# Attention of a two-layer diffusion backbone: one flat loop over all score tiles, and the transposed norm tiles evacuated by two engines

## The chip, the cores and the metric

The kernel runs on all 8 cores of one Trainium2 chip. Each core executes the same program on its own data: core pair 2b, 2b+1 works on sample b, and each core of the pair owns half of its 4096 latent tokens. The cores don't talk to each other. The metric is the device time of the slowest core, in microseconds (us).

## The reference, cut to what matters

```python
def even_layer(...):                      # layer 0; layer 1 is a Conformer convolution module
    h  = modulate(rms_norm(x, norm_g), sh, sc)          # adaLN shift and scale
    hc = modulate(rms_norm(ctx, norm_g), csh, csc)
    ...                                                  # one projection: gMLP u, v, gate; q, k, v; gate
    ob = blocked_diff_attention(q, k_all, v_all, lam)    # 8 heads, 4096 + 256 keys
    y = concat(chunk_gmlp(...) * silu(ag), diff_head_out(ob, ...) * silu(bg))
    return x + gt * (y @ w_out)

def diff_attend(q, k, v, lam):            # q, k carry two maps of 64 dims, v has 128 dims
    s = einsum('mbhqd,mbhkd->mbhqk', q, k) * (64 ** -0.5)
    p = softmax(s, axis=-1)
    p = p[0] - lam * p[1]
    return einsum('bhqk,bhkd->bhqd', p, v)
def diff_head_out(o, onorm_g, lambda_init):
    return rms_norm(o, onorm_g) * (1.0 - lambda_init)
```

## The kernel before

The program is a list of phases with a barrier between them: modulation vectors; norm and projections of the context half and then of the own half (`xprep`, `proj_phase`); the gMLP mix; attention (`attn_phase`); the output projection; `xprep` again for layer 1; projection, gate and convolution of layer 1; its layer norm; its output projection. Every engine has one queue in program order. `P.op` records for each tile buffer (`Buf`) its last writer and its readers, and adds semaphore waits from them: an instruction that writes a buffer waits for the last writer and for all readers since, one that reads waits for the last writer. A buffer is a name, not a region: two instructions that write different parts of one `Buf` are ordered one after the other.

**xprep** (L435 to L486, called three times, each for 17 token tiles of 128). Tiles go in groups of four (the last group has one). Per tile DVE squares and sums (L451), ACT takes the root (L454), DVE the reciprocal (L456), and ACT scales into `xn4` (L458). Per group there follow 16 column blocks c. PE transposes the group's tiles of block c into PSUM bank `c % 2` (L478), and DVE evacuates the bank with the modulation's scale and shift into `hT` (L482). All of `hT` is one `Buf`, `b_hT`. In the one group that holds latent and context tiles each block takes two evacuations, of 384 and 128 columns.

**attn_phase.** A block is one head (8) times one query tile of `FT` (four of 512 queries, the fifth of 128): 40 blocks. In a block, 34 key tiles kt run. Per key tile PE makes a pair of score matmuls, one for each map (L781, L783, 64 rows each), into one of two two-bank tiles `pp[si]`; ACT takes the exponential of both at once into one of three `pT` (L799); PE does four matmuls on it: the two value products into banks 4 and 5 (L807, L808) and the two column sums into bank 6 (L809, L811). In the code's order the pair of kt + 2 stands behind the exponential of kt and ahead of kt's value matmuls; the first two pairs of a block stand at its start.

At a block's end DVE copies banks 4 and 5 to `o1`, `o2` (L818, L820) and ACT copies the sums in bank 6 to `zs` (L822). The buffers `b_o[0]`, `b_o[1]` and `b_z` stand for the three banks, and the next block's first L807 writes all three. Then `lazy_step(7)` does one item of the modulation work that layer 0's gate and layer 1 need: at block ends 0 to 3 and 5 to 16 it is 64 small matmuls (L363) with two DVE additions (L368); at 4 and 18 it is a gate build (a chain of DVE, PE and ACT, L382 to L389); at 17 two DVE instructions; after that nothing. The rest of the block's normalization waits in `pend` in three stages, run after kt = 4, 7 and 10 of the next block: `stage_a` inverts the sums (DVE L827, 64 x 512) and broadcasts the first one (PE L829, DVE L832); `stage_b` does the second (L836, L839), combines (L841) and squares on ACT (L844); `stage_c` is the head norm and the gate (L848 to L857, with a square root on ACT at L851, ahead of and behind which the activation table is loaded). Block ends are counted from 0; qi is the query tile.

## Time and profile before

| | before |
|---|---|
| median of the 2 runs shown | 6877.7 us (6868.07 to 6887.34) |
| profiled execution, slowest core | 6492.69 us (span 6491.1 us) |
| spans of the eight cores | 6452.9 to 6491.1 us |
| mean granted TensorE clock, each core | 0.845 to 0.848 |
| PE, ACT, DVE busy | 74%, 36%, 25% of the span |
| attention, from 2104 to 4318 us of the span | 2214 us |
| the three xprep phases, at 165, 696 and 4640 us | 166, 146 and 160 us |

The rows further down are of core 3, the slowest. A busy time is the union of an engine's instructions; the idle time in brackets in a timeline is that just ahead of the row's first instruction, with what ended it. Matmul ends are modelled, so distances between starts are the better measure on PE.

### The profile page before, as it was taken

The page shows a single profiled execution, that of the slowest core. Times are in us where ns is not written, and L with a number is a line of the kernel's source. Part 1 is how long each engine was busy: PE and PEld are TensorE (multiplying, and loading weights), DVE is VectorE, ACT ScalarE, POOL GpSimd, SP SyncE. Part 2 cuts the span into 40 slices and gives each one's busy share as a digit, 9 for nine tenths or more (in the row PEclk, how much of TensorE's full clock was granted, in tenths as well). Part 3 has the DMA queues.
Part 4 walks back from the last instruction along what each step waited for, and adds up shares of the span by engine and source line. Part 5 has one row for each costly group of instructions (what it writes and reads, how often), then busy time and mean ns, then how long its engine had stood idle before and what let it go on. Part 6 is the DMA issues. An engine that isn't in the chain of part 4 may idle for free.

```text
span 6491.1 us, 70505 instructions; the slowest of 8 cores (6452.9 to 6491.1 us)
## 1 busy us (share of the span) xinstructions
PE 4798.1 (74%) x24322; PEld 1897.9 (29%) x24322; DVE 1596.0 (25%) x2500; ACT 2318.1 (36%) x2891; POOL 277.9 (4%) x232
## 2 busy tenths in 40 slices
PE   0268368789871878888788888849649999999349
PEld 0133133334430222222222122214324444444114
DVE  0532432230023111121211211113432211111453
ACT  0232233331150646566566666730122222222210
POOL 0000000000000000000000000000001111111000
PEclk9988678899985868787788888869769999999669
DMA  8352343443304222312000000036432222221256
GB/s 117 111 127 83 118 110 95 103 111 77 69 25 119 38 41 49 64 29 49 1 25 25 1 25 1 4 72 178 153 62 40 39 40 39 47 43 34 96 158 171
DMA packets 351750, 452.30 MB, mean 70 GB/s; under 512 B 149425, under 2 KB 258226, under 8 KB 339762
## 3 DMA queue, kind: packets, MB, share of 16 engines
q0 software_dynamic: 202272, 130.03, 14.6%
q1 hardware_dynamic: 130130, 283.16, 13.7%
q10 hardware_dynamic: 19008, 34.61, 1.4%
q8 instruction: 209, 3.42, 0.2%
q14 instruction: 131, 1.07, 0.1%
HBM read 473.44 MB, written 104.33 MB: 89 GB/s over the span
## 4 chain that ended last, share of the span: by engine, by line
PE 67%; DMA 12%; DVE 8%; ACT 7%; issue 5%; SPq 0%; DVEq 0%; ACTq 0%; POOL 0%; POOLq 0%
PE pp L1000 10%; PE pp L552 8%; PE pp L1033 7%; PE pp L910 7%; PE pp L807 7%; PE pp L781 7%; PE pp L809 7%; PE pp L617 5%; PE pp L808 5%; DMA arena<-rope_cos 2%; DMA arena<-e_w_in 2%; DVE arena L451 2%; ACT arena L799 2%; ACT arena L458 2%; DMA arena<-rope_sin 1%
## 5 line engine op out<-in xcount | busy, mean ns | idle before, releaser
L799 ACT ACTIVATE arena<-pp 128x1024 bf16<-128x1024 f32 (+1 forms) x1360 | 1200.5, 895 | 372.4 <-PE pp L783 368.9
L781 PE MATMUL pp<-arena 64*128 64x512 bf16 (+1 forms) x1360 | 534.2, 398 | 389.5 <-ACT arena L799 333.9
L552 PE MATMUL pp<-arena 128*128 128x512 bf16 (+1 forms) x3840 | 771.9, 363 | 63.4 <-DMA arena<-e_w_in 63.4
L1000 PE MATMUL pp<-arena 128*128 128x512 bf16 (+1 forms) x3584 | 695.5, 357 | 28.6 <-DMA arena<-o_w_in 28.6
L910 PE MATMUL pp<-arena 128*128 128x512 bf16 x2112 | 459.3, 381 | 262.9 <-DMA arena<-o_w_out 177.2
L807 PE MATMUL pp<-arena 128*128 128x512 bf16 (+1 forms) x1360 | 542.7, 399 | 13.5 <-PE pp L811 12.4
L808 PE MATMUL pp<-arena 128*128 128x512 bf16 (+1 forms) x1360 | 543.6, 400 | 0.0
L809 PE MATMUL pp<-arena 128*32 128x512 bf16 (+1 forms) x1360 | 538.1, 396 | 0.0
L783 PE MATMUL pp<-arena 64*128 64x512 bf16 (+1 forms) x1360 | 537.5, 400 | 0.0
L811 PE MATMUL pp<-arena 128*32 128x512 bf16 (+1 forms) x1360 | 537.0, 395 | 0.0
L1033 PE MATMUL pp<-arena 128*128 128x512 bf16 x1984 | 466.1, 399 | 79.8 <-DVE arena L1021 79.8
L552 PEld LDWEIGHTS pp<-arena 128*128 128x128 bf16 x3840 | 363.3, 103 | 457.1 <-issue 123.7
L1000 PEld LDWEIGHTS pp<-arena 128*128 128x128 bf16 x3584 | 330.7, 98 | 395.8 <-issue 30.6
L617 PE MATMUL pp<-arena 128*128 128x512 bf16 x1632 | 367.7, 390 | 32.2 <-DMA arena<-e_w_in 32.2
L478 PE MATMUL pp<-arena 128*128 128x128 bf16 x816 | 122.9, 298 | 357.5 <-ACT arena L458 275.4
L910 PEld LDWEIGHTS pp<-arena 128*128 128x128 bf16 x2112 | 207.2, 98 | 515.4 <-issue 268.6
L781 PEld LDWEIGHTS pp<-arena 64*128 64x128 bf16 x1360 | 126.7, 95 | 751.9 <-issue 724.7
L809 PEld LDWEIGHTS pp<-arena 128*32 128x32 bf16 x1360 | 129.7, 95 | 592.0 <-issue 590.5
L1033 PEld LDWEIGHTS pp<-arena 128*128 128x128 bf16 x1984 | 199.4, 101 | 341.3 <-issue 128.6
L818 DVE COPY arena<-pp 128x512 f32<-128x512 f32 (+1 forms) x40 | 24.5, 612 | 1055.8 <-PE pp L811 918.4
L1008 DVE TENSOR_TENSOR arena<-pp,arena 128x512 bf16<-128x512 f32 x64 | 44.4, 694 | 906.6 <-ACT arena L1004 906.6
L454 ACT ACTIVATE arena<-arena 128x1 f32<-128x1 f32 x51 | 15.0, 294 | 612.9 <-DMA arena<-X_s 332.0
(128 smaller groups left out, 4168.6 us busy)
## 6 DMA issues: line engine op xcount, KB each, us to landing
arena<-e_w_in POOLq DMA_DIRECT2D x18, 2048.0 KB, 16.9
arena<-xc SPq DMA_DIRECT2D x34, 1024.0 KB, 5.0
arena<-e_ada_w POOLq DMA_DIRECT2D x12, 2048.0 KB, 23.6
arena<-rope_cos SPq DMA_DIRECT2D x96, 256.0 KB, 3.2
arena<-rope_sin SPq DMA_DIRECT2D x96, 256.0 KB, 2.8
arena<-o_ada_w POOLq DMA_DIRECT2D x12, 2048.0 KB, 14.1
arena<-o_w_in POOLq DMA_DIRECT2D x48, 512.0 KB, 6.7
arena<-xc SPq DMA_DIRECT2D x68, 256.0 KB, 3.6
```

The lines of the kernel that those rows point to most:

```text
L552: ins = e.matmul(bank(pk)[:, 0:n], lhsT=wt[:, c, hh * 128:(hh + 1) * 128], rhs=hT[:, c, t0:t0 + n], start=(c == 0), stop=(c == 15))
L617: ins = e.matmul(bank(pk), lhsT=hT[:, c, t * 128:(t + 1) * 128], rhs=wt[:, c, :], start=(c == 0), stop=(c == 15))
L781: e.matmul(pp[si][:, 0, 0:n], lhsT=kT[i][0:64, kt * 128:(kt + 1) * 128], rhs=qT[i][0:64, t0:t0 + n], start=True, stop=True)
L783: return e.matmul(pp[si][:, 1, 0:n], lhsT=kT[i][64:128, kt * 128:(kt + 1) * 128], rhs=qT[i][64:128, t0:t0 + n], start=True, stop=True)
L799: P.op("act", lambda e, si=si, pi=pi, n=n: e.activation(out=pT[pi][:, :, 0:n], in_=pp[si][:, :, 0:n], func=AF.Exp, scale=0.125), reads=[b_ ...
L807: e.matmul(bank(4)[:, 0:n], lhsT=vh[i][:, kt, :], rhs=pT[pi][:, 0, 0:n], start=st, stop=sp_)
L808: e.matmul(bank(5)[:, 0:n], lhsT=vh[i][:, kt, :], rhs=pT[pi][:, 1, 0:n], start=st, stop=sp_)
L809: e.matmul(bank(6)[0:32, 0:n], lhsT=onesb[:, 0:32], rhs=pT[pi][:, 0, 0:n], start=st, stop=sp_, tile_position=(0, 0))
L811: return e.matmul(bank(6)[32:64, 0:n], lhsT=onesb[:, 0:32], rhs=pT[pi][:, 1, 0:n], start=st, stop=sp_, tile_position=(0, 32))
L910: ins = e.matmul(bank(pk), lhsT=hT[:, c, t * 128:(t + 1) * 128], rhs=wt[:, c, :], start=(c == 0), stop=(c == 15))
L1000: ins = e.matmul(bank(pk)[:, 0:n], lhsT=wt[:, c, k3 * 128:(k3 + 1) * 128], rhs=hT[:, c, t0:t0 + n], start=(c == 0), stop=(c == 15))
L1033: ins = e.matmul(bank(pk), lhsT=dg[:, tap, :], rhs=glub[gi][:, j4 * 512 + tap:j4 * 512 + tap + 512], start=(tap == 0), stop=(tap == 30))
```

## The change

In attention the two nested loops over blocks and the loop over key tiles become one loop over a list `its` of all 1360 (head, query tile, key tile). `issue_s(j + 2)` stands where the pair of kt + 2 stood, but runs on over block ends: the first two pairs of the next block are now issued ahead of the last two groups of value matmuls of this one. The block's end is the function `epilogue`. In it the copy of bank 6 on ACT and the inversion of `zs` in `stage_a` are gone; one DVE reciprocal reads bank 6 and writes `zs`, behind the two copies and ahead of `lazy_step`. Stages b and c are as before.

In `xprep` the transposes rotate over four banks rather than two, and odd blocks c are evacuated by ACT (`Identity` with the scale and the shift as operands of one column) in place of DVE.

```diff
-                pk = c % 2
+                pk = c % 4
...
                 for (v, tt0, ntt) in runs:
-                    P.op("dve", lambda e, ...: e.tensor_scalar(
-                        out=hT[:, c, ...], in0=bank(pk)..., scalar1=Gp[l][:, v, c:c + 1],
-                        scalar2=mT[l][:, v, c:c + 1], op0=ALU.mult, op1=ALU.add),
-                        reads=[pbuf[pk], b_mod], writes=[b_hT])
+                    if c % 2 == 0:
+                        P.op("dve", lambda e, ...: e.tensor_scalar(... the same ...),
+                            reads=[pbuf[pk], b_mod], writes=[b_hT])
+                    else:
+                        P.op("act", lambda e, ...: e.activation(
+                            out=hT[:, c, ...], in_=bank(pk)..., func=AF.Identity,
+                            scale=Gp[l][:, v, c:c + 1], bias=mT[l][:, v, c:c + 1]),
+                            reads=[pbuf[pk], b_mod], writes=[b_hT])
...
+        its = [(hd, qi, kt) for hd in range(8) for qi in range(len(FT)) for kt in range(34)]
...
+        def epilogue(hd, qi):
...
+            P.op("dve", lambda e: e.tensor_copy(out=o1[:, 0:n], in_=bank(4)[:, 0:n]), reads=[b_o[0]], writes=[b_o1])
+            P.op("dve", lambda e: e.tensor_copy(out=o2[:, 0:n], in_=bank(5)[:, 0:n]), reads=[b_o[1]], writes=[b_o2])
+            P.op("dve", lambda e: e.reciprocal(out=zs[0:64, 0:n], in_=bank(6)[0:64, 0:n]), reads=[b_z], writes=[b_zs])
+            lazy_step(7)
...
-                issue_s(0)
-                issue_s(1)
-                for kt in range(34):
...
-                    if kt + 2 < 34:
-                        issue_s(kt + 2)
...
-                P.op("act", lambda e, n=n: e.activation(out=zs[0:64, 0:n], in_=bank(6)[0:64, 0:n], func=AF.Copy),
-                     reads=[b_z], writes=[b_zs])
-                lazy_step(7)
-                def stage_a(n=n):
-                    P.op("dve", lambda e: e.reciprocal(out=zs[0:64, 0:n], in_=zs[0:64, 0:n]),
-                         reads=[b_zs], writes=[b_zs])
...
         load_head(0)
+        issue_s(0)
+        issue_s(1)
+        for j, (hd, qi, kt) in enumerate(its):
...
+            if j + 2 < len(its):
+                issue_s(j + 2)
...
+            P.op("pe", pv, reads=[b_pT[pi], b_in[i], b_const], writes=[b_o[0], b_o[1], b_z])
...
+            if kt == 33:
+                epilogue(hd, qi)
```

PE's queue around the end of block 21, before: the last group of value matmuls (L807 to L811), three score pairs (L781, L783), and the next block's first value matmul, the second L807. c_dve, c_act and c_pe are the semaphores that the three engines raise.

```order
L807 MATMUL pp<-arena 128x512 [waits c_act,c_pe]
L808 MATMUL pp<-arena 128x512
L809 MATMUL pp<-arena 32x512
L811 MATMUL pp<-arena 32x512
L781 MATMUL pp<-arena 128x512
L783 MATMUL pp<-arena 128x512
L781 MATMUL pp<-arena 128x512
L783 MATMUL pp<-arena 128x512
L781 MATMUL pp<-arena 128x512 [waits c_pe,c_act]
L783 MATMUL pp<-arena 128x512
L807 MATMUL pp<-arena 128x512 [waits c_dve]
L808 MATMUL pp<-arena 128x512
```

The same place in the changed kernel, where the score pair is L794, L796 and the value group L859 to L863: from the last matmuls of the next-to-last group on.

```order
L861 MATMUL pp<-arena 32x512
L863 MATMUL pp<-arena 32x512
L794 MATMUL pp<-arena 128x512 [waits c_act]
L796 MATMUL pp<-arena 128x512
L859 MATMUL pp<-arena 128x512 [waits c_pe]
L860 MATMUL pp<-arena 128x512
L861 MATMUL pp<-arena 32x512
L863 MATMUL pp<-arena 32x512
L794 MATMUL pp<-arena 128x512 [waits c_act]
L796 MATMUL pp<-arena 128x512
L859 MATMUL pp<-arena 128x512 [waits c_dve,c_pe]
L860 MATMUL pp<-arena 128x512
```

Two of the three score pairs have moved up: between the last group and the next block's first L859 one is left (the first lies above the rows shown, ahead of the next-to-last group). The first L859 still waits for DVE.

DVE's queue at the same block end, before: the end of the block-before's stage c, the two copies, the inversion of `zs` behind its wait for ACT's copy, and stage a.

```order
L855 TENSOR_TENSOR arena<-arena 128x512 [waits c_dve]
L857 SCALAR_TENSOR_TENSOR arena<-arena 128x512 [waits c_dve,d_sp_7,d_sp_3]
L818 COPY arena<-pp 128x512 [waits c_pe,c_dve]
L820 COPY arena<-pp 128x512
L827 RECIPROCAL arena<-arena 64x512 [waits c_act]
L832 TENSOR_TENSOR arena<-arena,pp 128x512 [waits c_dve,c_pe]
```

And in the changed kernel, where the copies are L803, L804 and the reciprocal is L805:

```order
L832 TENSOR_TENSOR arena<-arena 128x512 [waits c_dve]
L834 SCALAR_TENSOR_TENSOR arena<-arena 128x512 [waits c_dve,d_sp_7,d_sp_3]
L803 COPY arena<-pp 128x512 [waits c_pe,c_dve]
L804 COPY arena<-pp 128x512
L805 RECIPROCAL arena<-pp 64x512
L811 TENSOR_TENSOR arena<-arena,pp 128x512 [waits c_dve,c_pe]
```

The reciprocal stands at the same place; its source is now PSUM (pp) in place of SBUF (arena), and it no longer waits for ACT.

DVE's queue in xprep, around the evacuations of the first group, before:

```order
L456 RECIPROCAL arena<-arena 128x1 [waits c_act]
L482 TENSOR_SCALAR arena<-pp,arena 128x512 [waits c_pe]
L482 TENSOR_SCALAR arena<-pp,arena 128x512 [waits c_pe,c_dve] x15
L451 SCALAR_TENSOR_TENSOR arena<-arena 128x2048 [waits d_sp_1,c_act]
L456 RECIPROCAL arena<-arena 128x1 [waits c_act]
```

And in the changed kernel (DVE's evacuation is L483):

```order
L456 RECIPROCAL arena<-arena 128x1 [waits c_act]
L483 TENSOR_SCALAR arena<-pp,arena 128x512 [waits c_pe]
L483 TENSOR_SCALAR arena<-pp,arena 128x512 [waits c_pe,c_act] x7
L451 SCALAR_TENSOR_TENSOR arena<-arena 128x2048 [waits d_sp_1,c_dve]
L456 RECIPROCAL arena<-arena 128x1 [waits c_act]
```

Fifteen of sixteen evacuations that waited for PE and for DVE's own last write have become seven that wait for PE and for ACT. ACT's queue at that place in the changed kernel, with its evacuation L489:

```order
L458 ACTIVATE arena<-arena 128x2048 [waits d_sp_0,c_dve,c_act]
L489 ACTIVATE arena<-pp,arena 128x512 [waits c_pe,c_dve] x8
L454 ACTIVATE arena<-arena 128x1 [waits c_dve]
L458 ACTIVATE arena<-arena 128x2048 [waits d_sp_1,c_dve]
L454 ACTIVATE arena<-arena 128x1 [waits c_dve]
```

These eight wait for PE and for DVE; they stand between the group's last scaling (L458) and the next group's first root (L454).

## Rows read from the trace of the kernel before

**Rows 1.** The page: the span, and the costliest groups of attention (busy, mean ns; idle, releaser).

```profile
span 6491.1 us, 70505 instructions; the slowest of 8 cores (6452.9 to 6491.1 us)
...
L799 ACT ACTIVATE arena<-pp 128x1024 bf16<-128x1024 f32 (+1 forms) x1360 | 1200.5, 895 | 372.4 <-PE pp L783 368.9
L781 PE MATMUL pp<-arena 64*128 64x512 bf16 (+1 forms) x1360 | 534.2, 398 | 389.5 <-ACT arena L799 333.9
```

**Rows 2.** Attention: length, busy us of PE, PEld, DVE, ACT, POOL, granted clock, DMA share, GB/s.

```profile
2104.00:4318.00 2214.00, 1824.37 (x9448) 508.10 (x9448) 412.79 (x426) 1371.12 (x1568) 16.27 (x15) 0.81 0.13 27
```

**Rows 3.** PE timeline, end of block 21 (nothing lazy): start us, us, row [idle before].

```profile
3363.69 0.38 PE L807 MATMUL pp<-arena 128*128 128x512 bf16 x1 [0.15 <-PE pp L811]
...
3366.35 0.37 PE L781 MATMUL pp<-arena 64*128 64x512 bf16 x1 [1.21 <-ACT arena L799]
...
3366.68 0.39 PE L807 MATMUL pp<-arena 128*128 128x512 bf16 x1
...
3367.86 0.39 PE L807 MATMUL pp<-arena 128*128 128x512 bf16 x1
```

**Rows 4.** DVE timeline at that block end.

```profile
3364.79 0.69 DVE L818 COPY arena<-pp 128x512 f32<-128x512 f32 x1 [26.80 <-PE pp L811]
3365.39 0.68 DVE L820 COPY arena<-pp 128x512 f32<-128x512 f32 x1
3365.99 3.33 DVE L827 RECIPROCAL arena<-arena 64x512 f32<-64x512 f32 x1
```

**Rows 5.** ACT timeline at that block end.

```profile
3364.71 0.59 ACT L822 ACTIVATE arena<-pp 64x512 f32<-64x512 f32 x1 [1.92 <-PE pp L811]
```

**Rows 6.** PE timeline, end of block 0 (with lazy matmuls).

```profile
2149.44 1.85 PE L363 MATMUL pp<-arena 128*128 128x2 bf16 x64
...
2153.49 0.61 PE L807 MATMUL pp<-arena 128*128 128x512 bf16 x1
...
2155.53 0.61 PE L807 MATMUL pp<-arena 128*128 128x512 bf16 x1
```

**Rows 7.** DVE timeline at the end of block 0.

```profile
2150.23 0.68 DVE L820 COPY arena<-pp 128x512 f32<-128x512 f32 x1
...
2151.78 3.35 DVE L827 RECIPROCAL arena<-arena 64x512 f32<-64x512 f32 x1
```

**Rows 8.** PE timeline, end of block 23 (512 to 128 queries).

```profile
3478.91 0.22 PE L807 MATMUL pp<-arena 128*128 128x128 bf16 x1 [0.28 <-DVE arena L820]
```

**Rows 9.** PE timeline, end of block 24 (128 to 512 queries).

```profile
3518.19 0.61 PE L807 MATMUL pp<-arena 128*128 128x512 bf16 x1
```

**Rows 10.** DVE timeline at the end of block 24.

```profile
3516.37 0.93 DVE L827 RECIPROCAL arena<-arena 64x128 f32<-64x128 f32 x1
```

**Rows 11.** PE timeline, block 22 at stage b, after an idle stretch.

```profile
3381.42 0.42 PE L781 MATMUL pp<-arena 64*128 64x512 bf16 x1 [3.43 <-ACT arena L799]
...
3381.81 0.61 PE L807 MATMUL pp<-arena 128*128 128x512 bf16 x1
...
3383.85 0.61 PE L807 MATMUL pp<-arena 128*128 128x512 bf16 x1
...
3385.55 0.39 PE L807 MATMUL pp<-arena 128*128 128x512 bf16 x1
```

**Rows 12.** DVE timeline, xprep, the last evacuations of the first group.

```profile
204.59 1.20 DVE L482 TENSOR_SCALAR arena<-pp,arena 128x512 bf16<-128x512 bf16 x2 [0.36 <-PE pp L478]
206.14 1.20 DVE L482 TENSOR_SCALAR arena<-pp,arena 128x512 bf16<-128x512 bf16 x2 [0.36 <-PE pp L478]
207.26 2.28 DVE L451 SCALAR_TENSOR_TENSOR arena<-arena 128x2048 bf16<-128x2048 f32 x1
```

**Rows 13.** PE timeline, xprep, transposes of two blocks c.

```profile
202.26 1.24 PE L478 MATMUL pp<-arena 128*128 128x128 bf16 x8 [0.32 <-DVE arena L482]
```

**Rows 14.** Groups by shape, ACT: busy us, mean ns; idle before.

```profile
L583 ACT ACTIVATE arena<-pp,arena 128x512 bf16<-128x512 f32 x96 | 64.4, 671 | 97.0 <-PE pp L552 97.0
...
L1037 ACT ACTIVATE arena<-pp,arena 128x512 f32<-128x512 f32 x64 | 44.0, 688 | 420.6 <-PE pp L1033 420.6
```

More of the change, by code:

```diff
@@ L481, in xprep @@
                 for (v, tt0, ntt) in runs:
[L482 to L486 removed]
+                    if c % 2 == 0:
+                        P.op("dve", lambda e, c=c, pk=pk, tt0=tt0, ntt=ntt, t0=tl[0], v=v, l=l: e.tensor_scalar(
+                            out=hT[:, c, (t0 + tt0) * 128:(t0 + tt0 + ntt) * 128],
+                            in0=bank(pk)[:, 0:256].bitcast(BF16)[:, tt0 * 128:(tt0 + ntt) * 128],
+                            scalar1=Gp[l][:, v, c:c + 1], scalar2=mT[l][:, v, c:c + 1], op0=ALU.mult, op1=ALU.add),
+                            reads=[pbuf[pk], b_mod], writes=[b_hT])
+                    else:
+                        P.op("act", lambda e, c=c, pk=pk, tt0=tt0, ntt=ntt, t0=tl[0], v=v, l=l: e.activation(
+                            out=hT[:, c, (t0 + tt0) * 128:(t0 + tt0 + ntt) * 128],
+                            in_=bank(pk)[:, 0:256].bitcast(BF16)[:, tt0 * 128:(tt0 + ntt) * 128],
+                            func=AF.Identity, scale=Gp[l][:, v, c:c + 1], bias=mT[l][:, v, c:c + 1]),
+                            reads=[pbuf[pk], b_mod], writes=[b_hT])
     def dram_tile_src(src_d, base_tile, src_bufs=None):
@@ L773, in flush_one, with issue_s, f @@
                 pend.pop(0)()
+        its = [(hd, qi, kt) for hd in range(8) for qi in range(len(FT)) for kt in range(34)]
+        sis = {}
+        def issue_s(j):
+            hd, qi, kt = its[j]
+            i = hd % 2
+            t0, n = FT[qi]
+            si = sctr[0] % 2
+            sctr[0] += 1
+            sis[j] = si
+            def f(e):
+                e.matmul(pp[si][:, 0, 0:n], lhsT=kT[i][0:64, kt * 128:(kt + 1) * 128],
+                         rhs=qT[i][0:64, t0:t0 + n], start=True, stop=True)
+                return e.matmul(pp[si][:, 1, 0:n], lhsT=kT[i][64:128, kt * 128:(kt + 1) * 128],
+                                rhs=qT[i][64:128, t0:t0 + n], start=True, stop=True)
+            P.op("pe", f, reads=[b_in[i]], writes=[b_s[si]])
@@ new lines, in attn_phase, with pv @@
+            t0, n = FT[qi]
+            si = sis[j]
+            pi = pctr[0] % 3
+            pctr[0] += 1
+            P.op("act", lambda e, si=si, pi=pi, n=n: e.activation(
+                out=pT[pi][:, :, 0:n], in_=pp[si][:, :, 0:n], func=AF.Exp, scale=0.125),
+                reads=[b_s[si]], writes=[b_pT[pi]])
+            if j + 2 < len(its):
+                issue_s(j + 2)
+            def pv(e, kt=kt, pi=pi, i=i, n=n):
+                st, sp_ = (kt == 0), (kt == 33)
+                e.matmul(bank(4)[:, 0:n], lhsT=vh[i][:, kt, :], rhs=pT[pi][:, 0, 0:n], start=st, stop=sp_)
+                e.matmul(bank(5)[:, 0:n], lhsT=vh[i][:, kt, :], rhs=pT[pi][:, 1, 0:n], start=st, stop=sp_)
+                e.matmul(bank(6)[0:32, 0:n], lhsT=onesb[:, 0:32], rhs=pT[pi][:, 0, 0:n], start=st, stop=sp_,
+                         tile_position=(0, 0))
+                return e.matmul(bank(6)[32:64, 0:n], lhsT=onesb[:, 0:32], rhs=pT[pi][:, 1, 0:n], start=st,
+                                stop=sp_, tile_position=(0, 32))
@@ L864, in attn_phase @@
+            P.op("pe", pv, reads=[b_pT[pi], b_in[i], b_const], writes=[b_o[0], b_o[1], b_z])
+            if kt in (4, 7, 10):
+                flush_one()
+            if kt == 11 and qi == 0 and hd + 1 < 8:
+                load_head(hd + 1)
+            if kt == 33:
+                epilogue(hd, qi)
         while pend:
```

108 lines of the change are left out of this document (33 added, 75 removed).

## The prediction, made before the changed kernel ran

> **What bounds the kernel now.** I read the page first, then the engines by stretch, then timelines of single block ends. The page has a span of 6491.1 us, of which attention, the longest phase, takes 2214 us with PE busy for 1824 of them at a mean granted clock of 0.81 [rows 1, 2]. So PE sets the pace there and loses time in two ways: it stands still, 389.5 us ahead of the score matmuls alone, nearly all of it waiting for ACT's exponentials [rows 1], and it runs below full clock. Within a block at full clock a key tile takes 1.18 us on PE (3366.68 to 3367.86, [rows 3]). The timeline of a block end shows the standing still that the change aims at: two score pairs go out, PE waits 1.21 us for the first exponential, makes the third pair, and starts the next block's first value matmul at 3366.68 [rows 3].
>
> What else runs at that moment is what decides this case. DVE copies bank 4 at 3364.79 and bank 5 at 3365.39, and starts the reciprocal at 3365.99; it takes 3.33 us and ends at 3369.32 [rows 4]. Before, it reads `zs`, which ACT filled in 0.59 us from 3364.71 [rows 5]. So bank 6 was free at 3365.30, and nobody waited for the reciprocal.
>
> **The change, part by part.**
>
> *Score pairs moved ahead.* The work is the same; two pairs move from behind the last value groups to between them. A pair costs PE 0.33 us (3366.35 to 3366.68), and fills a hole of 0.15 us that PE has between two value groups without a pair [rows 3]: two pairs delay the last value group by about 2 x 0.18, say 0.3 us, at most 0.66. In return the 1.21 us of waiting is gone, if nothing else holds the next value matmul.
>
> *The reciprocal on bank 6.* Something else does. The first value matmul of a block writes banks 4, 5 and 6, and bank 6 is now read by the DVE reciprocal that stands behind both copies. Queued behind that matmul on PE are the score pair of kt + 3 and everything after it, and ACT has by then only the exponentials of the pairs already issued. I take the reciprocal's duration over from SBUF to PSUM: the copies' 0.69 us [rows 4] show no rate that a 3.33 us instruction would notice, since it spends several times their time on the same columns. Its bounds are 2.0 and 4.0 us. ACT's copy, 0.59 us in an idle stretch [rows 5], saves nothing.
>
> - Block ends from 512 to 512 queries with nothing lazy, 13 of 39. The value matmul starts at 3369.32 plus 0.05 in place of 3366.68: 2.7 us. With the tail's 0.3 it is 3.0. PE stands idle for about 4.5 us, from the end of the one remaining pair (issued at once) to 3369.4. After an idle stretch of 3.43 us the trace shows value groups 2.04 and 1.70 us apart (3381.81, 3383.85, 3385.55, [rows 11]) in place of 1.18, that is PE at the lower of its two clocks, 1.2 GHz for 2.4, and 1.4 us lost; the first groups behind the block end shown are 1.18 apart [rows 3]. I take 1.8 us, between 0 and 2.6 (three groups at 0.87). Together 13 x 4.8 = 62 us.
> - The same with lazy matmuls, 11 ends. At block 0 the second copy starts at 2150.23, so the reciprocal would start 0.60 later and end at 2154.18 [rows 4, 7]; the value matmul was at 2153.49 [rows 6]. With the tail 1.0 us each. The clock is already low there (2153.49 to 2155.53, 2.04 us), so no more: 11 us.
> - From 512 to 128 queries, 8 ends. Without lazy work (4): the value matmul was at 3478.91, released by the second copy [rows 8]; a reciprocal of 3.33 us started 0.1 before that copy's end holds it for 3.1 us, with the tail 3.4: 14 us. With lazy matmuls (3), whose 1.85 us [rows 6] hide part: 2.0 each, 6 us. At the two gate builds the chain's DVE work stands behind the reciprocal, 3.3 us at one and 0.93 us at the other, which is short [rows 10]: 4 us.
> - From 128 to 512 queries, 6 further ends. The short reciprocal ends at 3517.30, the value matmul was at 3518.19 [rows 9, 10]: it isn't held, the waiting for the exponential goes and two wide pairs at low clock come into the tail. Nearly even, -1 us in all (bounds -8 and +3).
>
> Attention: 62 + 11 + 14 + 6 + 4 - 1 = +96 us. Stages b and c are untouched.
>
> *Split evacuation in xprep.* Before, two blocks c take 1.55 us (204.59 to 206.14): two evacuations of 0.55 us, 0.10 us between them, and a wait of 0.36 us for PE, which had only two banks [rows 12]. Four banks end the wait for PE, since eight transposes take 1.24 us at most [rows 13]. But each evacuation writes `b_hT`, so ACT's waits for DVE's and the reverse. ACT's instruction isn't in the trace: with a column operand for the scale 0.671 us, one for the bias adds 0.10 (0.688 against the plain 0.59) [rows 5, 14], so about 0.77 us; bounds 0.60 and 0.90. Two blocks then take 0.55 + 0.77 + 2 x 0.10 = 1.52 us, the same as before. What is left: DVE's next squares (2.28 us from 207.26, [rows 12]) start while ACT still makes the last evacuation, 0.85 us earlier in 12 groups. With the few hundredths per pair -12 us in the three phases (bounds -30 and +12).
>
> On this the Trainium skill speaks for the change: PSUM — Partial Sum Buffer, Specifications (TRN2), says that ScalarE and VectorE can read PSUM in parallel at full bandwidth as long as they use different banks. The banks differ here, so by the page the two streams would overlap; the trace of before has no two such evacuations at once, so it neither agrees nor differs; by this rule the time would be that of the second rival below.
>
> *Sum.* 96 - 12 = +84 us on the profiled execution's 6492.7 us, to 6577, or +1.3%. That execution is 385 us faster than the median of the runs shown; no row says where those spend it. The parts of the sum are stalls of fixed length and few clock losses, so I carry it over in microseconds: 6877.7 + 84 = 6962 us.
>
> **The rivals.**
>
> - *The stall isn't there, and the kernel gets faster.* The place is the same: the first value matmul of a block. If the reciprocal from PSUM took under some 0.35 us (3366.68 less 3365.99, less the tail), block ends with nothing lazy would gain, and those with lazy work would below some 2.3 us. Without the stall the 14 ends with lazy matmuls gain about 1.6 us of waiting and 1.5 us of low clock each, 43 us, the others some 5, xprep 12: 6818 us. Against it: 3.33 us for 512 columns and 0.93 for 128 [rows 4, 10].
> - *The two evacuation streams overlap.* Then PE's transposes bound two blocks at 1.24 us: 12 groups x (8 x 0.31 + 0.85) = -40 us in place of -12, 6934 us. Against it stand the waits in the order rows.
> - *The clock costs more.* The low clock after the stall lasts until stage a, five more groups at 0.87 us in 24 blocks: +104 us, 7066 us. For it: attention runs at 0.81 already [rows 2]. Against it: at block 22 the third group's matmul is back at 0.39 us in place of 0.61 [rows 11].
> - *The timed runs feel the stall less.* If TensorE is slower in them, the wait for the first exponential was longer before, and less clock is left to lose: half of the clock term and 0.8 us less at each of 28 ends, +50 us, 6928 us.
>
> **How the numbers follow.** A change of under 2%, 138 us, is about what a measurement of this kernel can't tell from none. Chances: the forecast 0.64, the weaker stall 0.12, overlapping evacuations 0.08, the larger clock loss 0.10, no stall 0.06. The range leaves out the last two in the main: 6905 to 7025 us, which also takes in a reciprocal of 4.0 us (25 ends x 0.7 = +17) or 2.0 us (-35). Slower by over 2% comes from the larger clock loss, 0.10; faster by over 2% would need more than the no-stall case gives, 0.02; within 2%, 0.88. The sign is surer than the size: slower than before at about 0.9.
>
> **What would show it.** At the block ends of the changed kernel PE's L859 should be released by DVE L805, some 5 us after the last group's last matmul at ends to which no gate belongs, and its two successors should be 2.0 and 1.7 us apart. L794's waits for ACT should shrink and give way to about 100 us of idle time ahead of L859. The reciprocal at L805 should take 3.3 us. In xprep L483 and L489 should alternate without overlap at about 1.5 us a pair, L489 taking 0.77 us. The prediction is wrong if the reciprocal is much shorter, if the exponentials or stages b and c move, or if evacuations overlap.

## The result, and the profile after

The changed kernel is slower than the one before by 1.5%: the ratio of its time to the time before is 1.0151, with a 95% interval of 1.0124 to 1.0179. Its median of 11 runs is 6756.0 us beside 6874.5 us for the 10 runs of before that were made with it; both medians mix in executions in which whole dies were slowed, whatever the kernel, and the ratio and every comparison below leave these out. The profiled execution took 6584.4 us, where the one of before took 6492.7. Over the cores, the median span rose from 6474.9 to 6569.7 us, by 94.8. The forecast was +84.

| median over the cores, us | before | after | difference |
|---|---|---|---|
| the three xprep phases together | 454.9 | 440.2 | −14.7 |
| attention, first exponential's start to the last one's end | 2196.0 | 2302.9 | +106.9 |
| all else | 3824.0 | 3826.6 | +2.6 |

The page of the changed kernel has the span and the groups that answer to [rows 1]; columns are busy us, mean ns of one, then idle us of the engine ahead of the group and what ended it:

```profile
span 6582.8 us, 70270 instructions; the slowest of 8 cores (6553.4 to 6582.8 us)
...
L851 ACT ACTIVATE arena<-pp 128x1024 bf16<-128x1024 f32 (+1 forms) x1360 | 1205.8, 894 | 560.5 <-PE pp L796 557.6
L794 PE MATMUL pp<-arena 64*128 64x512 bf16 (+1 forms) x1360 | 552.4, 406 | 349.6 <-ACT arena L851 296.5
L859 PE MATMUL pp<-arena 128*128 128x512 bf16 (+1 forms) x1360 | 552.6, 406 | 125.7 <-DVE arena L805 80.1
```

PE's idle time ahead of the score matmuls fell by 40 us, from 389.5 to 349.6. Ahead of L859, the value matmul, it is now 125.7 us, 80.1 of them put down to L805, the reciprocal. ACT waited 560.5 us for scores instead of 372.4: the held value matmul holds up the exponentials too, while elsewhere PE still waits for them (296.5 us).

The same stretch as [rows 2], shifted by the change in length (length, busy us of PE, PEld, DVE, ACT, POOL, granted clock, DMA share, GB/s):

```profile
2090.00:4410.00 2320.00, 1853.41 (x9448) 509.30 (x9448) 408.49 (x423) 1355.27 (x1526) 15.98 (x14) 0.78 0.13 26
```

The matmuls are as many as before, 9448. They took 29 us more at a clock of 0.78 instead of 0.81, and the rest of the extra length is idle.

The end of block 21, which [rows 3] show for before, looks like this on PE in the changed kernel (start us, duration, row, and in brackets the idle time ahead with what ended it):

```profile
3389.16 0.39 PE L863 MATMUL pp<-arena 128*32 128x512 bf16 x1
3389.49 0.39 PE L794 MATMUL pp<-arena 64*128 64x512 bf16 x1
...
3394.53 0.58 PE L859 MATMUL pp<-arena 128*128 128x512 bf16 x1 [4.65 <-DVE arena L805]
...
3396.55 0.61 PE L859 MATMUL pp<-arena 128*128 128x512 bf16 x1
...
3398.60 0.52 PE L859 MATMUL pp<-arena 128*128 128x512 bf16 x1
...
3399.91 0.39 PE L859 MATMUL pp<-arena 128*128 128x512 bf16 x1
```

DVE at that block end:

```profile
3389.73 0.69 DVE L803 COPY arena<-pp 128x512 f32<-128x512 f32 x1 [26.52 <-PE pp L863]
3390.34 0.68 DVE L804 COPY arena<-pp 128x512 f32<-128x512 f32 x1
3390.94 3.34 DVE L805 RECIPROCAL arena<-pp 64x512 f32<-64x512 f32 x1
```

And ACT:

```profile
3387.66 1.02 ACT L851 ACTIVATE arena<-pp 128x1024 bf16<-128x1024 f32 x1 [0.16 <-PE pp L796]
...
3390.03 1.02 ACT L851 ACTIVATE arena<-pp 128x1024 bf16<-128x1024 f32 x1 [0.16 <-PE pp L796]
...
3396.78 1.02 ACT L851 ACTIVATE arena<-pp 128x1024 bf16<-128x1024 f32 x1 [5.72 <-PE pp L796]
```

The score pairs are there early: the new block's first exponential starts at 3387.66 and ends at 3388.68, before the last value matmuls of the old block start (3389.16); the row at 3390.03 is the third. But bank 6 is being read until 3394.28 (3390.94 + 3.34), and 0.25 us later the value matmul goes. Its successors are 2.02 and 2.05 us apart, then 1.31: PE has fallen from 2.4 to 1.2 GHz (the granted clock is 1.00 up to the block end, 0.50 from 3395 to 3398 and 1.00 again from 3399). ACT's 5.72 us of idle time shows the score pair that is queued behind the held value matmul.

In xprep the last blocks c of the first group look like this on all engines (the place of [rows 12]):

```profile
204.99 0.78 ACT L489 ACTIVATE arena<-pp,arena 128x512 bf16<-128x512 bf16 x1 [0.75 <-DVE arena L483]
205.88 0.54 DVE L483 TENSOR_SCALAR arena<-pp,arena 128x512 bf16<-128x512 bf16 x1 [0.98 <-ACT arena L489]
206.34 2.28 DVE L451 SCALAR_TENSOR_TENSOR arena<-arena 128x2048 bf16<-128x2048 f32 x1
206.51 0.78 ACT L489 ACTIVATE arena<-pp,arena 128x512 bf16<-128x512 bf16 x1 [0.74 <-DVE arena L483]
```

Each evacuation is released by the other engine's: two engines take turns, 1.52 us a pair (204.99 to 206.51), and nothing overlaps but the next squares at 206.34, which start ahead of ACT's last evacuation.

### The profile page after: what moved, and what is told of

Its sections match the earlier page's. It is cut to its first block, busy times and chain, and to the rows that moved or that the text cites. A ratio compares the mean times of both kernels' runs of the same rounds, so it can differ in the third digit from the quotient of the medians.

```text
span 6582.8 us, 70270 instructions; the slowest of 8 cores (6553.4 to 6582.8 us)
## 1 busy us (share of the span) xinstructions
PE 4824.5 (73%) x24322; PEld 1904.9 (29%) x24322; DVE 1531.0 (23%) x2372; ACT 2392.0 (36%) x2979; POOL 277.8 (4%) x232
## 4 chain that ended last, share of the span: by engine, by line
PE 65%; DMA 12%; DVE 9%; ACT 8%; issue 6%; SPq 0%; DVEq 0%; ACTq 0%; POOL 0%; POOLq 0%
PE pp L1008 10%; PE pp L559 7%; PE pp L1041 7%; PE pp L859 7%; PE pp L918 7%; PE pp L794 7%; PE pp L861 7%; PE pp L624 5%; PE pp L860 5%; DMA arena<-rope_cos 2%; DMA arena<-e_w_in 2%; DVE arena L451 2%; DMA arena<-rope_sin 2%; ACT arena L458 1%; DMA arena<-e_ada_w 1%
## 5 line engine op out<-in xcount | busy, mean ns | idle before, releaser
L851 ACT ACTIVATE arena<-pp 128x1024 bf16<-128x1024 f32 (+1 forms) x1360 | 1205.8, 894 | 560.5 <-PE pp L796 557.6
L794 PE MATMUL pp<-arena 64*128 64x512 bf16 (+1 forms) x1360 | 552.4, 406 | 349.6 <-ACT arena L851 296.5
L1008 PE MATMUL pp<-arena 128*128 128x512 bf16 (+1 forms) x3584 | 696.6, 357 | 26.8 <-DMA arena<-o_w_in 26.8
L859 PE MATMUL pp<-arena 128*128 128x512 bf16 (+1 forms) x1360 | 552.6, 406 | 125.7 <-DVE arena L805 80.1
L796 PE MATMUL pp<-arena 64*128 64x512 bf16 (+1 forms) x1360 | 555.1, 408 | 0.0
L863 PE MATMUL pp<-arena 128*32 128x512 bf16 (+1 forms) x1360 | 542.2, 399 | 0.0
L559 PEld LDWEIGHTS pp<-arena 128*128 128x128 bf16 x3840 | 365.5, 103 | 454.0 <-issue 118.6
L1008 PEld LDWEIGHTS pp<-arena 128*128 128x128 bf16 x3584 | 331.0, 98 | 394.8 <-issue 30.2
L918 PEld LDWEIGHTS pp<-arena 128*128 128x128 bf16 x2112 | 207.7, 98 | 513.0 <-issue 267.1
L794 PEld LDWEIGHTS pp<-arena 64*128 64x128 bf16 x1360 | 129.9, 96 | 716.6 <-issue 687.0
L1041 PEld LDWEIGHTS pp<-arena 128*128 128x128 bf16 x1984 | 199.8, 101 | 341.5 <-issue 129.6
L803 DVE COPY arena<-pp 128x512 f32<-128x512 f32 (+1 forms) x40 | 24.5, 611 | 1063.5 <-PE pp L863 957.3
L859 PEld LDWEIGHTS pp<-arena 128*128 128x128 bf16 x1360 | 134.0, 99 | 459.5 <-issue 429.0
```

Of the source, the lines that this page charges most:

```text
L559: ins = e.matmul(bank(pk)[:, 0:n], lhsT=wt[:, c, hh * 128:(hh + 1) * 128], rhs=hT[:, c, t0:t0 + n], start=(c == 0), stop=(c == 15))
L794: e.matmul(pp[si][:, 0, 0:n], lhsT=kT[i][0:64, kt * 128:(kt + 1) * 128], rhs=qT[i][0:64, t0:t0 + n], start=True, stop=True)
L796: return e.matmul(pp[si][:, 1, 0:n], lhsT=kT[i][64:128, kt * 128:(kt + 1) * 128], rhs=qT[i][64:128, t0:t0 + n], start=True, stop=True)
L851: P.op("act", lambda e, si=si, pi=pi, n=n: e.activation(out=pT[pi][:, :, 0:n], in_=pp[si][:, :, 0:n], func=AF.Exp, scale=0.125), reads=[b_ ...
L859: e.matmul(bank(4)[:, 0:n], lhsT=vh[i][:, kt, :], rhs=pT[pi][:, 0, 0:n], start=st, stop=sp_)
L863: return e.matmul(bank(6)[32:64, 0:n], lhsT=onesb[:, 0:32], rhs=pT[pi][:, 1, 0:n], start=st, stop=sp_, tile_position=(0, 32))
```

## The experiments

Three readings were to be separated: the stall behind the reciprocal (the forecast), the early pairs doing something by themselves, and the clock. Attention is again given as the median over the cores, from the first exponential's start to the last one's end: 2196.0 us before, 2302.9 after.

**Reciprocal alone.** The kernel before, with its nested loops, and the reciprocal reading bank 6:

```diff
-                P.op("act", lambda e, n=n: e.activation(out=zs[0:64, 0:n], in_=bank(6)[0:64, 0:n], func=AF.Copy),
+                P.op("dve", lambda e, n=n: e.reciprocal(out=zs[0:64, 0:n], in_=bank(6)[0:64, 0:n]),
                      reads=[b_z], writes=[b_zs])
```

> The kernel before with nested loops, and only the reciprocal moved onto bank 6 at the block's end. Theory: the same stall without any prefetch, attention 2296 us (2285 to 2305; the changed kernel's 2303 less the tail's 0.2 us in 32 blocks). Rival (the flat loop costs): attention stays at 2196 us.

Attention took 2304.3 us, the profiled execution 6597.7, xprep as before. Its PE rows at a block end with nothing lazy:

```profile
3397.35 0.37 PE L781 MATMUL pp<-arena 64*128 64x512 bf16 x1 [1.11 <-ACT arena L799]
...
3400.57 0.58 PE L807 MATMUL pp<-arena 128*128 128x512 bf16 x1 [2.83 <-DVE arena L822]
```

The wait for the exponential is back (1.11 us), and behind it PE stands for the reciprocal all the same (2.83). The reciprocal alone makes all of attention's loss, and with it there the early pairs are worth 1.4 us in 2303, less than the cores of one execution differ: they move a wait, since the value matmul goes when the reciprocal ends in either case.

**Reciprocal twice.** The changed kernel with L805 issued twice; the second writes the same values.

```diff
             P.op("dve", lambda e: e.reciprocal(out=zs[0:64, 0:n], in_=bank(6)[0:64, 0:n]), reads=[b_z], writes=[b_zs])
+            P.op("dve", lambda e: e.reciprocal(out=zs[0:64, 0:n], in_=bank(6)[0:64, 0:n]), reads=[b_z], writes=[b_zs])
```

> The changed kernel with the reciprocal of bank 6 made twice in a row, the same result. Theory with a clock loss that is already full: 32 ends longer by 3.34 us and nothing more, attention 2303 + 107 = 2410 us, 2400 to 2416. Rival (the clock loss grows with the idle stretch): one more slow group of 0.87 us in 24 blocks, 2431 us or more.

Attention took 2415.9 us. 32 ends of 512 queries x 3.34 us is 107, and the measured step is +113.0. The row at that block end:

```profile
3459.05 0.58 PE L860 MATMUL pp<-arena 128*128 128x512 bf16 x1 [8.11 <-DVE arena L806]
```

The idle time grew from 4.65 to 8.11 us, by one reciprocal and 0.12 us. 32 ends at 3.45 us make 110 of the 113, and the step stayed short of the 2431 or more of a clock that falls further or for longer: behind a stop of 4.65 us, a longer one costs little beyond its length.

**Reciprocal of 128 columns.** Only columns 0 to 127 of the 512 are inverted, the others of `zs` keep a constant, so most of the normalization is left out. A first run of it, 6933.5 us, gave nothing comparable; the numbers are of a second.

```diff
-            P.op("dve", lambda e: e.reciprocal(out=zs[0:64, 0:n], in_=bank(6)[0:64, 0:n]), reads=[b_z], writes=[b_zs])
+            P.op("dve", lambda e: e.reciprocal(out=zs[0:64, 0:128], in_=bank(6)[0:64, 0:128]), reads=[b_z], writes=[b_zs])
```

> The same kernel as e3_recip_128 again, since all cores of that run had stretches of a lower clock in which nothing can be compared: the changed kernel with a reciprocal over only 128 of bank 6's columns (the rest of the sums is left uninverted). Theory: attention 2205 us, 2183 to 2226, by 32 ends that are 2.4 us shorter and up to 24 slow starts that go. Rival (the order of the score pairs costs): 2303 us.

The ratio to before is 0.9968 (0.9934 to 1.0003), attention 2198.3 us. So the length of the read of bank 6 sets the loss: 2.4 us less at each of 32 ends took away 105 us at 77 us of stall; the rest, 28 us, is what PE got back in clock in the groups behind (on core 2 about 1.0 us at each of the 24 ends between blocks of 512). A stop remains, since the two copies ahead of the short reciprocal still hold bank 6. PE's rows at a block end:

```profile
3335.07 0.63 PE L861 MATMUL pp<-arena 128*128 128x512 bf16 x1 [2.63 <-DVE arena L806]
3336.71 0.61 PE L860 MATMUL pp<-arena 128*128 128x512 bf16 x1
```

**Bank 6 copied by ACT, as before, in the flat loop.**

```diff
-            P.op("dve", lambda e: e.reciprocal(out=zs[0:64, 0:n], in_=bank(6)[0:64, 0:n]), reads=[b_z], writes=[b_zs])
+            P.op("act", lambda e: e.activation(out=zs[0:64, 0:n], in_=bank(6)[0:64, 0:n], func=AF.Copy), reads=[b_z], writes=[b_zs])
...
             def stage_a():
+                P.op("dve", lambda e: e.reciprocal(out=zs[0:64, 0:n], in_=zs[0:64, 0:n]), reads=[b_zs], writes=[b_zs])
```

> The changed kernel with one part undone: bank 6 is copied to zs by ACT at the block's end and inverted in stage a, as in the kernel before; flat loop and split evacuation stay. Attention is told as the median over the cores of the time from the first exponential's start to the last one's end: 2196 us before, 2303 us in the changed kernel. Theory (the reciprocal on bank 6 is the stall): from the last L863 of a block to the next L859 some 2.4 us in place of 5.4 at ends with nothing lazy, 2.7 with lazy matmuls, and the first groups behind it back at 1.18 us; attention 2176 us (2160 to 2195), a profile of about 6457 us, so a little under the kernel before. Rival (issuing two score pairs early is itself what costs, through the tail and the clock): attention stays at 2290 us or more.

The ratio to before is 0.9992 (0.9946 to 1.0039). The loss of the changed kernel is gone, about 110 us against its fastest runs. But the 36 us expected below the kernel before aren't in the ratio: three runs took 6469.0 to 6474.8 us and one 6512.5, where before took 6485 to 6495. Attention as a whole can't be compared in this run's profile, but single block ends can. This one, with lazy matmuls, has a granted clock of 1.00 up to the end:

```profile
2434.02 0.59 ACT L805 ACTIVATE arena<-pp 64x512 f32<-64x512 f32 x1 [2.15 <-PE pp L864]
...
2434.51 3.90 ACT L852 ACTIVATE arena<-pp 128x1024 bf16<-128x1024 f32 x4
...
2435.66 0.37 PE L794 MATMUL pp<-arena 64*128 64x512 bf16 x1
```

ACT's copy stands in its queue ahead of the new block's first exponential and itself waits for the old block's last value matmul. So that exponential starts at 2434.51, though its scores were there before 2432, and PE's next pair and value matmul wait for it. From the last value matmuls to the first new one it is 2.46 us, as expected and as long as before at ends with nothing lazy: the early pairs bring nothing there. And the second and third groups behind run slow: the value groups are 1.18, 1.95 and 1.86 us apart, at a granted clock of 0.55 from 2437 to 2440. At ends with lazy matmuls the groups were slow before, too; at ends with nothing lazy, where none was [rows 3], this is a loss.

**Bank 6 copied by DVE behind its two copies, in the flat loop.** The same edit with `tensor_copy` on DVE in place of ACT's activation.

> The changed kernel with bank 6 copied by DVE as the third copy (0.69 us in place of 3.34) and inverted in stage a. Theory: from the last value matmul's start to the next block's first 2.7 us in place of 5.37 at the 32 long ends, and the clock kept behind most of the 24 ends between long blocks: 32 x 2.6 + 24 x 1.6 = 122 us less, attention 2180 us (2165 to 2205). Rival (only ACT's copy can free the bank in time, any third instruction on DVE stalls PE into the low clock): 2240 us or more.

The ratio is 0.9977 (0.9959 to 0.9996), 6477.0 to 6485.8 us; attention took 2196.6 us where 2180 was expected and 2205 was still within it. On core 2, the 13 ends from 512 to 512 queries with nothing lazy lost 20 us against before, the 11 with lazy work gained 24. PE's rows at one of the first kind:

```profile
3335.07 0.38 PE L860 MATMUL pp<-arena 128*128 128x512 bf16 x1 [1.99 <-DVE arena L805]
...
3336.78 0.61 PE L860 MATMUL pp<-arena 128*128 128x512 bf16 x1
...
3338.83 0.39 PE L860 MATMUL pp<-arena 128*128 128x512 bf16 x1
...
3340.01 0.39 PE L860 MATMUL pp<-arena 128*128 128x512 bf16 x1
```

The stop is 1.99 us and is followed by groups 1.71 and 2.05 us apart, then 1.18. Before, PE was split by a pair after 1.21 us and no slow group followed [rows 3]. Over the 13 ends such a stop costs 1.43 us of clock on average, where the expectation had the clock kept behind most ends. In the run with ACT's copy, 27 of the 37 ends between blocks of 512 that its trace has whole and at full clock lose about the same behind their 2.46 us, which likely took most of what it missed.

**Evacuations of xprep tracked apart.** DVE's and ACT's evacuations write disjoint blocks c of `hT`. They were given a buffer name each, so neither waits for the other; the rest is the changed kernel.

```diff
+        b_hd, b_ha = Buf("hT_dve"), Buf("hT_act")
...
-                            reads=[pbuf[pk], b_mod], writes=[b_hT])
+                            reads=[pbuf[pk], b_mod], writes=[b_hd])
...
-                            reads=[pbuf[pk], b_mod], writes=[b_hT])
+                            reads=[pbuf[pk], b_mod], writes=[b_ha])
```

> The changed kernel with one edit in xprep: DVE's evacuations record their writes to hT in one Buf and ACT's in another, so that neither waits for the other; the barrier behind xprep keeps the readers right. Times are medians over the cores, from the first squares (L451) of an xprep to its last transpose: 154.7, 150.7, 149.5 us before and 151.2, 145.6, 143.4 us in the changed kernel. Theory (the shared Buf serializes the two engines): two blocks c are then bound by ACT's 0.78 plus its 0.1 between two of its own, or by eight transposes, some 1.2 us in place of 1.52, so 8 x 0.3 = 2.4 us less in each of 4 groups and a little in the last: about 141, 135 and 133 us. Rival (the engines, or PSUM, are what limits, not the order): no change from 151, 146, 143.

The three phases took 126.4, 123.2 and 122.1 us: 371.7 in all, 83.2 less than before and 68.5 less than with the change. Only xprep is read from this execution (the version with both repairs, below, has the same 371.4). A group of four tiles:

```profile
222.51 6.36 PE L479 MATMUL pp<-arena 128*128 128x128 bf16 x60 [21.02 <-ACT arena L459]
223.62 6.96 ACT L490 ACTIVATE arena<-pp,arena 128x512 bf16<-128x512 bf16 x8 [1.46 <-PE pp L479]
...
224.98 0.55 DVE L484 TENSOR_SCALAR arena<-pp,arena 128x512 bf16<-128x512 bf16 x1 [0.31 <-PE pp L479]
```

ACT makes its eight evacuations without a gap in 6.96 us, 0.87 each, DVE its own beside them, and each waits only for PE. A group takes about 7.4 us in place of 12.2. The direction was right, the size was not: the expectation, like the rival of the forecast, had PE's transposes as the floor at 1.24 us for eight, from [rows 13]. That row holds a wait of about 0.27 us between its two blocks, and its transposes start 0.107 us apart. Elsewhere in this run they start 0.055 us apart and eight take 0.61; why those of [rows 13] were slower isn't shown:

```profile
198.49 0.61 PE L479 MATMUL pp<-arena 128*128 128x128 bf16 x8 [0.17 <-PE pp L479]
```

**Four banks alone.** The kernel before with `pk = c % 4` in place of `pk = c % 2`, everything on DVE.

> The kernel before with one edit: the transposes rotate over four banks, and DVE still evacuates all of them. Theory (before, half of the evacuations waited for PE with two banks, 0.36 us in 1.55; without that wait DVE alone makes two blocks in 1.30 us): 8 x 0.25 = 2.0 us less in each full group, three phases of about 147, 143 and 142 us, so four banks alone bring as much as four banks and a split with waits in between. Rival (the split is what brings xprep's gain): no more than 1 us less than before in each phase.

```profile
221.82 10.30 DVE L482 TENSOR_SCALAR arena<-pp,arena 128x512 bf16<-128x512 bf16 x16 [3.20 <-PE pp L478]
```

147.0, 141.3 and 139.8 us, 26.8 less than before in all, where the changed kernel has 14.7 less; attention stayed at 2194.9. DVE runs its 16 evacuations back to back in 10.30 us, 0.64 each. Four banks alone bring more than the change did: moving half the work to ACT gave 12 us back, as long as the two engines wait for each other. Two engines with two banks weren't tried.

**Both repairs together.** The changed kernel with the two buffer names; bank 6 copied by ACT, but issued behind the next block's first exponential; and the first value matmuls of a block waiting for bank 4, 5 and 6 one by one:

```diff
+            if zcp:
+                zcp.pop()()
...
+            if kt == 0:
+                P.op("pe", lambda e, kt=kt, pi=pi, i=i, n=n: e.matmul(
+                    bank(4)[:, 0:n], lhsT=vh[i][:, kt, :], rhs=pT[pi][:, 0, 0:n], start=True, stop=False),
+                    reads=[b_pT[pi], b_in[i]], writes=[b_o[0]])
...
+                P.op("pe", pz, reads=[b_pT[pi], b_const], writes=[b_z])
```

> The changed kernel with the two evacuation Bufs of the run above, and a block's end without the stall: ACT copies bank 6 behind the next block's first exponential, the inversion is back in stage a, and the first value matmuls of a block are recorded one bank at a time, so that each waits for its own bank's copy alone. Theory: the first value matmul follows the last of the block before by 1.5 us (5.37 in the changed kernel, 2.46 before), with lazy matmuls by 2.5 us (5.37, and 4.37 before), and the clock stays up behind them; attention 2134 us (2110 to 2165), with xprep a profile of about 6400 us, 1.4% under the kernel before. Rival (early score pairs bring nothing even without the stall): attention at 2175 us or more.

```profile
3269.76 0.38 PE L871 MATMUL pp<-arena 128*128 128x512 bf16 x1 [0.69 <-DVE arena L805]
...
3270.36 0.38 PE L874 MATMUL pp<-arena 128*128 128x512 bf16 x1 [0.22 <-DVE arena L806]
```

PE stops for 0.69 and 0.22 us at the same kind of block end. Attention took 2138.1 us, 57.9 less than before and 164.8 less than the changed kernel; the fastest run was 6344.5 us, beside 6504.9 to 6552.5 for before in the same rounds. There is no interval for it.

**The same without early pairs.** Each block issues its first two pairs itself again:

```diff
-            if j + 2 < len(its):
+            if kt + 2 < 34:
                 issue_s(j + 2)
...
+            if kt == 0:
+                issue_s(j)
+                issue_s(j + 1)
```

> The kernel e9_by_bank with one part undone: the first two score pairs of a block are issued at its start again, no pair crosses a block's end; the late copy of bank 6, the waits bank by bank and the two evacuation Bufs stay. Attention was 2138 us with early pairs. Theory (without the stall the early pairs are worth the wait for the first exponential, 1.2 us at each of 39 ends, and at the ends with lazy matmuls the clock too): 39 x 1.0 + 14 x 1.5 = 60 us more, attention 2198 us (2175 to 2215). Rival (the waits bank by bank and the late copy were what brought e9_by_bank its 58 us under the kernel before): attention at 2155 us or less.

Attention took 2192.4 us, 54 more than with early pairs, and the ratio to before is 0.9892 (0.9837 to 0.9946), at 6406.1 to 6445.0 us.

```profile
3306.77 0.37 PE L796 MATMUL pp<-arena 64*128 64x512 bf16 x1 [1.11 <-ACT arena L855]
```

The 1.11 us wait for the exponential stands there again. So the early pairs, worth 1.4 us under the reciprocal's stall, are worth 54 where nothing else holds the value matmul: 1.4 us at each of 39 ends, on core 2 1.3 where nothing is lazy and 2.1 where lazy matmuls run (512 to 512 queries). Nor does the other half do it alone: the late copy and the waits bank by bank without early pairs are 3.6 us better than before (2196.0 to 2192.4), early pairs with a third DVE copy no better (2196.6), and both together 57.9 better. The late copy and the waits bank by bank weren't run apart.

**Late ACT work as well.** What was still left in all these kernels are the stops of [rows 11], where ACT stands in its queue for the square of stage b and the root of stage c. Here these two are issued some key tiles behind the DVE and PE work they read, and the root is made by Ln and Exp, which takes out 79 of attention's 80 table loads of 1.28 us (40 at the exponential's line, 40 at the root's) and a reciprocal:

```diff
-                P.op("act", lambda e: e.activation(out=rs[:, 0:n], in_=bank(7)[:, 0:n], func=AF.Sqrt,
-                                                   bias=epsc, scale=1.0 / 128),
-                     reads=[pbuf[7], b_const], writes=[b_rs])
-                P.op("dve", lambda e: e.reciprocal(out=rs[:, 0:n], in_=rs[:, 0:n]), reads=[b_rs], writes=[b_rs])
+            def stage_c2():
+                P.op("act", lambda e: e.activation(out=rs[:, 0:n], in_=bank(7)[:, 0:n], func=AF.Ln,
+                                                   bias=epsc, scale=1.0 / 128),
+                     reads=[pbuf[7], b_const], writes=[b_rs])
+                P.op("act", lambda e: e.activation(out=rs[:, 0:n], in_=rs[:, 0:n], func=AF.Exp, scale=-0.5),
+                     reads=[b_rs], writes=[b_rs])
...
-            pend.extend([stage_a, stage_b, stage_c])
+            pend.extend([stage_a, stage_b, stage_b2, stage_c, stage_c2])
...
-            if kt in (4, 7, 10):
+            if kt in (4, 7, 11, 13, 16):
```

> The run above with one more edit: stage b's square and stage c's root, both on ACT, are issued four and three key tiles after the instructions that feed them (stages at kt 4, 7, 11, 13, 16, the next head's loads at kt 18), and the root is taken by Ln and Exp, without a change of activation table. Theory (the larger stall of attention is ACT's queue standing behind these two instructions, 5.95 and 6.5 us between value groups in place of 1.18, each followed by two or three groups at the low clock): about 5.3 and 5.9 us less in each of 32 blocks and 3 each in the 8 short ones, some 400 us; attention 1730 us (1660 to 1800). Rival (PE or ACT are near their bound there and the time comes back elsewhere): attention at 2000 us or more.

Attention took 1736 to 1738 us on cores 0 to 3. The same kernel again, for an interval:

> The same kernel as e10_late_act again, for an interval: its one undisturbed time was 5955.6 us. Attention 1737 us as in that run's undisturbed cores; against the kernel before 0.917 (0.91 to 0.925).

The ratio to before is 0.9184 (0.914 to 0.9228), attention 1738.1 us, the profiled execution 5956.9. This version is 8.2% faster than the kernel before, and faster than the changed kernel by more. The view of its exponentials' line (times in ns: shortest, median, longest; first and last start in us):

```profile
L859 ACT ACTIVATE arena<-pp x1360: 364/1023/1026, 2056.7 to 3795.2; 128x1024 bf16<-128x1024 f32 x156, 128x256 bf16<-128x256 f32 x39
L859 ACT ACT_TABLE_LOAD  x1: 1283/1283/1283, 2055.4 to 2055.4; - x1
```

Attention in columns as in [rows 2], first for the version with both repairs:

```profile
2049.00:4183.00 2134.00, 1790.87 (x9431) 507.58 (x9431) 408.96 (x417) 1367.88 (x1564) 15.98 (x14) 0.83 0.14 27
```

and for this one (core 4; the slowest core's record lacks over 130 matmuls):

```profile
2056.00:3796.00 1740.00, 1675.27 (x9443) 500.23 (x9442) 295.43 (x380) 1281.24 (x1526) 15.98 (x14) 0.90 0.17 33
```

PE's idle time in attention went from 343 to 65 us, and its busy time fell by 116 us at a granted clock of 0.90 instead of 0.83: the stops cost their own length and, behind them, about 0.4 us of clock for each us of stop. The waits of the score matmuls for exponentials (us in total, times, longest), first of the changed kernel:

```profile
PE pp L794 <- ACT arena L851: 296.5, 81, 4.8
```

and of this one:

```profile
PE pp L796 <- ACT arena L859: 10.6, 33, 1.2
```

The shares of the later issue and of the missing table loads weren't measured apart.

## Why the prediction was right, step by step

The forecast was +84 us on the profiled execution and it came +91.7 (6492.7 to 6584.4); +1.3% was said, +1.5% measured. The recorded 6962 us laid the 84 onto the median of the runs of before, 6877.7. With the measured ratio that median gives 6981.6, inside the range of 6905 to 7025; the plain median of the changed kernel's runs, 6756.0, lies outside it. That a stall costs the same microseconds in longer executions was an assumption, and no run tests it.

Attention alone was forecast at +96 and came to +106.9; the 2.7 us more that xprep gained hid a part of that.

By kind of block end, measured on core 2 of both traces from the middle of one block to the middle of the next, summed over the ends of a kind; the last column is the distance from the last value matmuls to the next block's first:

| ends | forecast us | measured us | first value matmul before → after |
|---|---|---|---|
| 512→512, nothing lazy, 13 | +62 | +62.7 | 2.46 → 5.37 |
| 512→512, lazy, 11 | +11 | +13.3 | 4.32 → 5.37 |
| 512→128, nothing lazy, 4 | +14 | +15.3 | 2.00 → 5.37 |
| 512→128, lazy, 3 | +6 | +6.9 | 3.19 → 5.37 |
| gate builds, 2 | +4 | +4.8 | 28.45 → 32.20, 29.07 → 29.57 |
| 128→512, 6 | −1 | +2.9 | 2.69 → 2.07, 4.50 → 2.56 |

- *The stall* was right in place, cause and size: 5.37 us at every 512-column end, whatever the old wait had been, because the reciprocal alone sets it. Per end with nothing lazy it is +2.91 where 2.7 was said. Of the 0.2 missing, all is the release: PE starts 0.25 us behind the reciprocal's end (3394.28 to 3394.53), and the sum had 0.05.
- *The tail*, 0.3 said, is 0.21. *The clock*, 1.8 said, is 1.97 over the first three groups; less 0.27 in the rest of the block. The sum per end is 4.82 us, where 4.8 was said; so close a hit is in part luck, since stall and first groups came out larger and tail and rest smaller.
- *128→512* is the mis-sized term, though a small one: the first value matmul does come 0.63 to 1.94 us earlier, but tail (0.66) and head (0.70 to 0.93) take that back at low clock: +2.9 instead of −1, inside its bounds of −8 and +3.
- *Reciprocal from PSUM*: carried over from SBUF at 3.33, measured 3.34 (106.9 us for 32). The bound for one of 4.0 us counts 25 ends, +17; 32 blocks of 512 queries end with it, so it should have been some +21.
- *xprep*, −12 said, −14.7 measured. ACT's evacuation is 0.777 us where 0.77 was worked out from two neighbours, the pair 1.52 as said, the squares start ahead of ACT's last evacuation as said.
- *Rivals.* "No stall" and "the clock costs more" fell with the rows of block 21: a stall of 4.65 us, and the fourth group is back at full speed. "The streams overlap" fell for this kernel, since each evacuation is released by the other's. It was also mispriced: −40 us was said and without the cross waits it is −83, because the row of transposes that bounded it held a wait and slower transposes. "The timed runs feel the stall less" was about executions longer than the profiled one and stays untested: the ratio, +1.5%, is of runs as fast as the profile, +1.4%.

On those streams the Trainium skill, PSUM — Partial Sum Buffer, Specifications (TRN2), says that ScalarE and VectorE can read PSUM in parallel at full bandwidth in different banks. The trace of the version with two buffer names agrees: side by side DVE still takes 0.544 us a block and ACT 0.777, as long as in the changed kernel, where they took turns. What kept the changed kernel from the overlap was a dependency, not the memory.

The groups by shape of the changed kernel, for the two durations that the forecast had to take from neighbours:

```profile
L805 DVE RECIPROCAL arena<-pp 64x512 f32<-64x512 f32 x32 | 106.9, 3340 | 0.0
...
L489 ACT ACTIVATE arena<-pp,arena 128x512 bf16<-128x512 bf16 x88 | 68.4, 777 | 76.0 <-DVE arena L483 75.0 <-PE pp L478 1.0
```

The second row has 75.0 us in which ACT waited for DVE's evacuation of another block, and 1.0 for PE.

## What to carry to other kernels

When work is issued earlier to fill a hole, ask which reader of a buffer is then the last one: a prefetch of score pairs was worth 54 us with bank 6 freed early, and 1.4 with a 3.34 us reciprocal reading it. Free an accumulator by a short operation (a copy), do the slow arithmetic from the copy, and look at what the copy stands ahead of in its engine's queue: ACT's copy ahead of the next block's first exponential took back what the early pairs gave. Splitting an evacuation over two engines gained only where their writes were tracked apart: 1.52 us a pair with a shared buffer name, 0.87 with two, and 1.29 with DVE alone on four banks.

## What the runs showed of the hardware

- A stop of 1.99 us on PE was followed by two groups at the lower clock (1.71 and 2.05 us apart instead of 1.18), one of 1.21 us by none. The first three groups lost 1.43 us behind the stop of 1.99 and 1.97 us behind one of 4.65 (means of 13 ends). The stop alone doesn't set the loss: with ACT's copy in the flat loop, 37 ends had the same 2.46 us between value matmuls and groups 1.18 us apart ahead of them; the next three groups took 4.94 to 5.14 us at 27 of them and 3.55, full clock, at ten.
- From the end of DVE's reciprocal to the start of the value matmul that waited for it, it was 0.25 to 0.26 us, at most block ends of the changed kernel.
- A reciprocal of 64x512 fp32 took 3.34 us from PSUM and 3.33 to 3.35 from SBUF; with 128 columns 0.94.
- Eight 128x128 transposes took 0.61 us at starts 0.055 us apart; a row of eight with 1.24 us had them 0.107 apart and a wait inside. The duration of a merged row is an upper bound.
